# Transposing only the filled rows of an expert's tokens, and the last LayerNorm spread over three engines

## The chip, the cores and the metric

One core of a Trainium2 chip. The metric is device microseconds from start to end of one launch; the profile is one execution of the same program. TensorE multiplies and transposes, VectorE, ScalarE and GpSimd work elementwise, SyncE issues most DMAs.

## What is computed

One inference step of a decoder layer for 1024 prompt tokens and 64 sample tokens: a projection, three token mixers, a LayerNorm, a mixture of 16 experts, and a second LayerNorm. The change touches the last two:

```python
xp = _layer_norm(alpha * xp + _moe(xp, *moe_w), ln2_w[l], ln2_b[l])
...
def _layer_norm(x, w, b):
    mu = mean(x); var = mean((x - mu) ** 2)
    return (x - mu) * rsqrt(var + LN_EPS) * w + b
...
# _moe: each token goes to the top 2 experts of its top group
h = silu(t @ w_gate[e]) * (t @ w_up[e])      # 1024 -> 256
y = h @ w_down[e]                            # 256 -> 1024, weighted and summed over the token's 2 experts
```

All is float32. There are 1088 tokens, held as 9 tiles of 128 rows, the last of 64.

## The kernel before

Stages follow one another: projection, maxima, attention, merge, output projection with the first LayerNorm (`mix_`), routing (`route_`), experts (`moe_`), and the final stage (`final_`). In each, every engine runs its own program, and semaphores order them. An engine's instructions start in their written order; a wait holds all that stands behind it.

**Experts.** Each expert has 192 slots for tokens (CAP), in two parts: 128 rows and 64 rows. For each expert GpSimd gathers both parts by indirect DMA into `xg`, TensorE transposes them (`turn`, line 2509) in four quarters of four transposes, alternating between the two PSUM banks 2 and 3, ScalarE copies each quarter to `xgt` (L2556), TensorE multiplies by the gate and up weights (`ups`, L2519), ScalarE and VectorE form the hidden values (L2561, L2596, L2598), TensorE multiplies by the down weights (`downs`, L2529), VectorE and ScalarE copy the two parts of the result out (L2601, L2568), and GpSimd scatters them. A quarter covers two blocks of 128 columns, each as part 0 and then part 1. Both transposes are full 128 x 128 operations; rows 64 to 127 of part 1 were set to zero once (L2588), and TensorE waits for that. TensorE's order is: ups of expert e, turn of expert e+1, downs of expert e. Turn q waits until ScalarE has copied quarter q-2. The counts of LEAD are only offsets that make these waits positive. The weights come by DMA from SyncE's queue, double buffered.

**Final stage.** SyncE loads the two LayerNorm parameters and the expert outputs of a tile pairwise (`pair`, six buffers). ScalarE scales the first output by its router weight (L2644), VectorE adds the residual (L2652) and the second output (L2655), takes the statistics (L2658, L2660) and adds epsilon (L2662, `ve2`). GpSimd computes the power -1/2 (L2636). VectorE then makes two passes over the tile: L2667 subtracts the mean and multiplies by the weight, L2670 multiplies by the root and adds the bias. SyncE stores the tile. VectorE handles tiles strictly one after another.

Of the kernel before, what the change touches and what calls it, by code (L numbers as in the profile page):

```python
# [16 lines left out]
ALU = mybir.AluOpType  # L17
ACT = mybir.ActivationFunctionType
AX = mybir.AxisListType

P = 128
D = 1024
# [4 lines left out]
NT = PT + 1  # L27
# [19 lines left out]
CAP = 192  # L47
# [28 lines left out]
def rows(t):  # L76
    return P if t < PT else ND
# [122 lines left out]
def phase(k, tag, sbs, sems):  # L200

    nc, st = k.nc, ExitStack()
    b = {n: st.enter_context(nc.sbuf_tensor(f"{tag}_{n}", shape, I32 if n in INDICES else F32R if n in PARTS else F32)) for n, shape in sbs.items()}
    s = {n: nc.alloc_semaphore(f"{tag}_{n}") for n in sems}
    k.used += s.values()
    return st, b, s
# [2197 lines left out]
def experts(k, most, ew, ews):  # L2404
# [5 lines left out]
    nc, io = k.nc, k.io  # L2410
# [1 line left out]
    st, b, s = phase(k, "moe", dict(idx_all=[P, 2, NE, 2], idx_from=[P, 2, 2], idx_to=[P, 2, 2], xg=[P, 2, 2, D], xgt=[P, 2, KD, CAP],  # L2412
                                    sg=[P, 2, CAP], hid=[P, 2, CAP], y_out=[P, 2, 2, D]),
                     ["turned", "xt_copied", "up_mm", "sg_done", "silu_done", "hid_done", "down_mm", "y0_done", "y1_done",
                      "idx_zeroed", "xg_zeroed", "idx_loaded", "idx_copied", "pool_at", "y_stored", "y_free"]
                     + [f"{n}{i}" for n in ("gathered",) for i in range(2)])
    LEAD = {"xt_copied": 2, "turned": 8, "up_mm": 4, "hid_done": 2, "down_mm": 4, "y0_done": 1, "y1_done": 1, "y_free": 2}
    parts = [(0, P), (P, CAP - P)]
# [1 line left out]
    def after(name, count):  # L2420

        return count + LEAD.get(name, 0)
# [8 lines left out]
    with st, nc.Block() as block:  # L2431
# [67 lines left out]
        @block.tensor  # L2499
        def _(pe):  # L2500
            def turn(rnd, g, h, x):

                pe.wait_ge(s[f"gathered{x}"], h * 32 + 32)
                for q in range(TURN):
                    pe.wait_ge(s["xt_copied"], g * TURN + after("xt_copied", q - 1))
                    for kk in (2 * q, 2 * q + 1):
                        for j, (p0, n) in enumerate(parts):
                            c0 = (kk % 2) * 2 * P + p0
                            mm = nc.tensor.transpose(k.ps[2 + q % 2][:, c0:c0 + P], b["xg"][:, x, j, kk * P:(kk + 1) * P], k.c("ident"))
                    mm.then_inc(s["turned"], 1)  # L2510

            def ups(g, h, x):
                pe.wait_ge(ews[f"wgu_loaded{x}"], h * 32 + 32)
                pe.wait_ge(s["xt_copied"], g * TURN + after("xt_copied", TURN))
                for fh in range(2):
                    pe.wait_ge(s["hid_done"], g * 2 + after("hid_done", fh - 1))
                    for c0, wt in ((0, ew["wg"]), (CAP, ew["wu"])):
                        for kk in range(KD):
                            mm = nc.tensor.matmul(k.ps[fh][:, c0:c0 + CAP], wt[:, x, kk, fh * P:(fh + 1) * P], b["xgt"][:, x, kk, :], start=(kk == 0), stop=(kk == KD - 1))  # L2519
                    mm.then_inc(s["up_mm"], 1)  # L2520

            def downs(g, h, x):
                pe.wait_ge(ews[f"wd_loaded{x}"], h * 16 + 16)
                pe.wait_ge(s["hid_done"], g * 2 + after("hid_done", 2))
                for j, (p0, n) in enumerate(parts):
                    pe.wait_ge(s[f"y{j}_done"], g + after("y0_done", 0))
                    for half in range(2):
                        for c in range(2):
                            mm = nc.tensor.matmul(k.ps[4 + 2 * j + half][0:n, :], b["hid"][:, c, p0:p0 + n], ew["wd"][:, x, c, half * 512:(half + 1) * 512], start=(c == 0), stop=(c == 1))  # L2529
                    mm.then_inc(s["down_mm"], 1)  # L2530

            def one_round(rnd):
                G, HH = rnd * NE, rnd * (NE // 2)

                def pair(i, last):
                    ups(G + i * 2, HH + i, 0)
                    turn(rnd, G + i * 2 + 1, HH + i, 1)
                    downs(G + i * 2, HH + i, 0)
                    ups(G + i * 2 + 1, HH + i, 1)
                    if not last:  # L2540
                        turn(rnd, G + i * 2 + 2, HH + i + 1, 0)
                    downs(G + i * 2 + 1, HH + i, 1)

                pe.wait_ge(s["xg_zeroed"], 1)
                turn(rnd, G, HH, 0)
                with pe.Fori(0, NE // 2 - 1) as i:
                    pair(i, False)
                pair(NE // 2 - 1, True)
            all_rounds(pe, one_round)

        @block.scalar
        def _(act):
            def copies(g, x):
                for q in range(TURN):
                    act.wait_ge(s["turned"], g * TURN + after("turned", q + 1))
                    nc.scalar.copy(b["xgt"][:, x, 2 * q:2 * q + 2, :], k.ps[2 + q % 2][:, :].rearrange("p (k c) -> p k c", k=2)[:, :, 0:CAP]).then_inc(s["xt_copied"], 1)  # L2556

            def sigmoids(g):
                for fh in range(2):
                    act.wait_ge(s["up_mm"], g * 2 + after("up_mm", fh + 1))  # L2560
                    nc.scalar.activation(b["sg"][:, fh, :], k.ps[fh][:, 0:CAP], ACT.Sigmoid).then_inc(s["sg_done"], 1)  # L2561

            def second_rows(g, x):

                n = CAP - P
                act.wait_ge(s["down_mm"], g * 2 + after("down_mm", 2))
                act.wait_ge(s["y_free"], g + after("y_free", -1))
                nc.scalar.copy(b["y_out"][0:n, x, 1, :], k.psum[0:n, 6:8, :].rearrange("p b c -> p (b c)")).then_inc(s["y1_done"], 1)  # L2568

            def one_round(rnd):  # L2570
                G = rnd * NE

                def pair(i, last):
                    for x in range(2):
                        sigmoids(G + i * 2 + x)
                        if not (last and x == 1):
                            copies(G + i * 2 + (x + 1), 1 - x)
                        second_rows(G + i * 2 + x, x)

                copies(G, 0)  # L2580
                with act.Fori(0, NE // 2 - 1) as i:
                    pair(i, False)
                pair(NE // 2 - 1, True)
            all_rounds(act, one_round)

        @block.vector
        def _(dve):
            nc.vector.memset(b["xg"][CAP - P:P, :, 1, :], 0.0).then_inc(s["xg_zeroed"], 1)  # L2588

            def one_round(rnd):  # L2590
                with dve.Fori(0, NE // 2) as i:
                    for x in range(2):
# [12 lines left out]
def combine_norm(k, x1, weight):  # L2605

    nc, io = k.nc, k.io
    RB = 6
    st, b, s = phase(k, "final", dict(l2w=[P, D], l2b=[P, D], stats2=[P, 12], mv2=[P, NT, 2], ve2=[P, NT], rstd2=[P, NT], pair=[P, RB, 2, D]),
                     ["ln2_par", "row1_scaled", "sum1", "sum2", "st2", "mv2_done", "ve2_done", "rs2", "y_mul", "y_done", "y_stored"]  # L2610
                     + [f"rows_loaded{i}" for i in range(RB)])
    with st, nc.Block() as block:  # L2612
        @block.sync
# [16 lines left out]

        @block.gpsimd
        def _(pool):
            for t in range(NT):
                r = rows(t)
                pool.wait_ge(s["ve2_done"], t + 1)
                nc.gpsimd.tensor_tensor(b["rstd2"][0:r, t:t + 1], b["ve2"][0:r, t:t + 1], k.c("minus_half", r, 0, 1), ALU.pow).then_inc(s["rs2"], 1)  # L2636

        @block.scalar
        def _(act):
            for t in range(NT):  # L2640
                r = rows(t)
                act.wait_ge(s[f"rows_loaded{t % RB}"], 16 * (t // RB + 1))
                row = b["pair"][0:r, t % RB, 0, :]
                nc.scalar.activation(row, row, ACT.Copy, scale=weight[0:r, 0, t:t + 1]).then_inc(s["row1_scaled"], 1)  # L2644

        @block.vector
        def _(dve):
            def add(t):
# [12 lines left out]
                dve.wait_ge(s["mv2_done"], t + 1)  # L2661
                nc.vector.tensor_scalar(b["ve2"][0:r, t:t + 1], b["mv2"][0:r, t, 1:2], EPS, None, ALU.add).then_inc(s["ve2_done"], 1)  # L2662

            def weigh(t):
                r = rows(t)
                x = x1[0:r, t, :]
                nc.vector.scalar_tensor_tensor(x, x, b["mv2"][0:r, t, 0:1], b["l2w"][0:r, :], ALU.subtract, ALU.mult).then_inc(s["y_mul"], 1)  # L2667
                dve.wait_ge(s["y_mul"], t + 1)
                dve.wait_ge(s["rs2"], t + 1)  # L2669
                nc.vector.scalar_tensor_tensor(x, x, b["rstd2"][0:r, t:t + 1], b["l2b"][0:r, :], ALU.mult, ALU.add).then_inc(s["y_done"], 1)  # L2670

            for t in range(NT):
                add(t)
                if t == 0:
                    dve.wait_ge(s["ln2_par"], 32)
                weigh(t)


def build(nc, io):
    with ExitStack() as stack:  # L2680
# [51 lines left out]
        with ExitStack() as es:  # L2732
            ew = {"wg": left(es, "expert_gate_w", [P, 2, KD, FE]), "wu": left(es, "expert_up_w", [P, 2, KD, FE]), "wd": left(es, "expert_down_w", [P, 2, 2, D])}
            ews = {f"{n}{x}": nc.alloc_semaphore(f"expert_{n}{x}") for n in ("wgu_loaded", "wd_loaded") for x in range(2)}
            route(k, weight, most, ew, ews)
            experts(k, most, ew, ews)
        combine_norm(k, x1, weight)


# [21 lines left out]
```

## Time and profile before

| | us |
|---|---|
| median of 3 runs | 1871.56 (1867.48 to 1871.8) |
| the profiled execution's own time | 1871.8 |
| its span in the trace | 1870.0 |
| TensorE busy in the span | 1558.4 |
| VectorE busy | 582.3 |
| ScalarE busy | 370.7 |
| GpSimd busy | 284.9 |

The expert stage lies between about 1456 and 1790 us of the span, the final stage from 1792 to the end. The table's busy times are sums over stages with different limits; what a stage waits for is read from the rows of that stage. PE is TensorE's matmul, PEld its weight load, DVE VectorE, ACT ScalarE, POOL GpSimd, SP SyncE. A shape like 64\*128 64x64 reads: stationary operand of 64 rows by 128 columns, moving operand of 64 rows by 64 columns. A matmul's shown duration contains its pipeline, so consecutive ones overlap in the rows; the step from start to start is what one costs. Durations of other engines contain a wait that comes after their start.

### The profile page before, as it was taken

Reading aid. Unit: us, or ns where it says so; the run is one execution under the profiler, and the core shown is the slowest. Engines: PE = TensorE matmul, PEld = TensorE weight load, DVE = VectorE, ACT = ScalarE, POOL = GpSimd, SP = SyncE. Lnnn points to the kernel's source line nnn. Section 1 sums busy time; section 2 is a strip of 40 time slices with the busy share of each in tenths; the row PEclk is TensorE's granted clock in tenths of the full one; section 3 lists DMA queues with packets and bytes.
Section 4 is the critical chain, followed back from the end, with each engine's and each line's share of the span. In section 5 each row is a group of like instructions: output and inputs, shape, how many; then the busy total and the mean of one; then the engine's idle time right before and its main releaser. Section 6 shows DMA issues by size and latency. Waiting matters only on the chain. (4 is left out here: it accounts for less than half of the span.)

```text
span 1870.0 us, 20980 instructions
## 1 busy us (share of the span) xinstructions
PE 1558.4 (83%) x8066; PEld 1179.3 (63%) x8066; DVE 582.3 (31%) x1360; ACT 370.7 (20%) x634; POOL 284.9 (15%) x345
## 2 busy tenths in 40 slices
PE   2899988997999999587799987989980899999900
PEld 2799988997979799454344434644550677777600
DVE  4123102212223130287433534722223011111148
ACT  2421212311212211210133322201010121212120
POOL 3312100010010000022012210004233212222011
PEclk9899999987999999788799998999875899999955
DMA  6144474334232144810000006640214577786361
GB/s 172 37 147 149 134 124 136 117 85 122 72 112 69 47 80 163 260 29 2 24 1 6 23 17 237 190 159 19 82 57 127 157 248 235 237 255 226 108 253 73
DMA packets 201651, 223.96 MB, mean 120 GB/s; under 512 B 61864, under 2 KB 171496, under 8 KB 199804
## 3 DMA queue, kind: packets, MB, share of 16 engines
q1 hardware_dynamic: 191596, 189.17, 33.7%
q0 software_dynamic: 9968, 33.61, 5.6%
q8 instruction: 57, 0.93, 0.2%
q14 instruction: 30, 0.25, 0.0%
HBM read 163.60 MB, written 60.21 MB: 120 GB/s over the span
## 5 line engine op out<-in xcount | busy, mean ns | idle before, releaser
L1282 PE MATMUL psum<-proj_x_hi,proj_w_hi 128*128 128x362 f32 (+1 forms) x1056 | 363.0, 344 | 4.2 <-DVE proj_w_lo L1404 2.5
L1282 PE MATMUL psum<-proj_x_lo,proj_w_hi 128*128 128x362 f32 (+1 forms) x1056 | 353.7, 335 | 0.0
L1282 PE MATMUL psum<-proj_x_hi,proj_w_lo 128*128 128x362 f32 (+1 forms) x1056 | 353.1, 334 | 0.0
L1282 PEld LDWEIGHTS psum<-proj_x_hi,proj_w_hi 128*128 128x128 f32 x1056 | 205.8, 195 | 9.8 <-issue 3.4
L1282 PEld LDWEIGHTS psum<-proj_x_lo,proj_w_hi 128*128 128x128 f32 x1056 | 205.6, 195 | 0.0
L1282 PEld LDWEIGHTS psum<-proj_x_hi,proj_w_lo 128*128 128x128 f32 x1056 | 205.0, 194 | 0.0
L1404 DVE TENSOR_TENSOR proj_w_lo<-proj_w_raw,proj_w_hi 128x1024 fp32r<-128x1024 f32 x44 | 53.9, 1226 | 316.8 <-ACT proj_w_hi L1315 316.7
L2194 PE MATMUL psum<-mix_w_o,y_t 128*128 128x512 f32 (+1 forms) x288 | 128.1, 607 | 6.1 <-DMA mix_w_o<-in_w_out 6.1
L2529 PE MATMUL psum<-expert_down_w,moe_hid 128*128 128x512 f32 (+1 forms) x256 | 114.9, 596 | 1.2 <-issue 1.2
L1990 PE MATMUL psum<-attn_probs,z_values 128*128 128x512 f32 (+3 forms) x288 | 106.9, 494 | 5.2 <-POOL attn_probs L2028 3.4
L2093 PE MATMUL psum<-branches_t,merge_branch_w 128*128 128x362 f32 (+1 forms) x288 | 90.4, 477 | 21.3 <-DMA merge_branch_w<-in_w_branch 21.3
L2194 PEld LDWEIGHTS psum<-mix_w_o,y_t 128*128 128x128 f32 (+1 forms) x288 | 54.2, 190 | 78.2 <-issue 71.5
L1344 ACT ACTIVATE proj_sig<-psum,proj_bias 128x362 f32<-128x362 f32 (+1 forms) x72 | 40.4, 564 | 284.9 <-PE psum L1282 271.8
L2519 PEld LDWEIGHTS psum<-moe_xgt,expert_gate_w 128*128 128x128 f32 x512 | 83.2, 190 | 13.1 <-issue 13.1
L2093 PEld LDWEIGHTS psum<-branches_t,merge_branch_w 128*128 128x128 f32 x288 | 55.7, 194 | 55.5 <-DMA branches_t<-branch_scratch 21.4
L2519 PE MATMUL psum<-moe_xgt,expert_gate_w 128*128 128x192 f32 x512 | 90.1, 329 | 0.7 <-ACT moe_xgt L2556 0.7
L2519 PE MATMUL psum<-moe_xgt,expert_up_w 128*128 128x192 f32 x512 | 88.4, 326 | 0.0
L2519 PEld LDWEIGHTS psum<-moe_xgt,expert_up_w 128*128 128x128 f32 x512 | 84.1, 190 | 0.0
L2009 ACT ACTIVATE attn_probs<-psum 128x1024 f32<-128x1024 f32 (+3 forms) x72 | 55.9, 776 | 122.8 <-PE psum L1977 122.8
L2529 PEld LDWEIGHTS psum<-expert_down_w,moe_hid 128*128 128x128 f32 (+1 forms) x256 | 39.3, 163 | 64.7 <-issue 64.7
L1990 PEld LDWEIGHTS psum<-attn_probs,z_values 128*128 128x128 f32 x288 | 46.8, 190 | 51.1 <-issue 44.8
L2596 DVE TENSOR_TENSOR moe_sg<-moe_sg,psum 128x192 f32<-128x192 f32 x32 | 11.4, 355 | 211.2 <-ACT moe_sg L2561 211.2
(433 smaller groups left out, 1926.9 us busy)
## 6 DMA issues: line engine op xcount, KB each, us to landing
proj_w_raw<-in_w_in SPq DMA_DIRECT2D x43, 512.0 KB, 4.6
expert_gate_w<-in_moe_w_gate SPq DMA_DIRECT2D x16, 1024.0 KB, 9.0
expert_up_w<-in_moe_w_up SPq DMA_DIRECT2D x16, 1024.0 KB, 11.3
expert_down_w<-in_moe_w_down SPq DMA_DIRECT2D x16, 1024.0 KB, 5.4
merge_sig<-gate_scratch SPq DMA_DIRECT2D x24, 544.0 KB, 4.0
gate_scratch<-proj_sig SPq DMA_DIRECT2D x48, 181.0 KB, 1.9
final_pair<-expert_rows SPq DMA_DIRECT2D x8, 1024.0 KB, 11.2
feature_scratch<-proj_feat SPq DMA_DIRECT2D x13, 512.0 KB, 3.0
```

The source lines that it names most:

```text
L1282: mm = nc.tensor.matmul(k.ps[u % RING][:, 0:w], b[wt][:, x % 2, kk, :], b[xx][:, kk, a0:a0 + w], start=(kk == 0 and i == 0), stop=(kk == K ...
L1344: nc.scalar.activation(b["sig"][:, nsig % SIG, 0:w], ps[:, 0:w], ACT.Identity, bias=b["bias"][:, x:x + 1]).then_inc(s["evac_done"], 1)
L1404: nc.vector.tensor_tensor(b["w_lo"][:, x % 2], b["w_raw"][:, x % RAW], b["w_hi"][:, x % 2].bitcast(F32), ALU.subtract).then_inc(s["w_lo_do ...
L1990: mm = nc.tensor.matmul(O(g, e)[:, q0 - 512 * c:q1 - 512 * c], values_of(kind, 2 * hp + e, j), b["probs"][:, u % PR, e, 0:q1 - q0], start= ...
L2009: nc.scalar.activation(b["probs"][:, u % PR, :, 0:q1 - q0], k.psum[:, 2 * (u % 2):2 * (u % 2) + 2, 0:q1 - q0], ACT.Exp).then_inc(s["exped" ...
L2093: mm = nc.tensor.matmul(k.ps[u % 8][:, 0:w], b["branch_w"][:, g % RING, kk, :], br_all[:, 2 * m + kk, a0:a0 + w], start=(kk == 0), stop=(k ...
L2194: mm = nc.tensor.matmul(k.ps[2 * (t % 2) + half][0:r, :], y[:, kk, t * P:t * P + r], b["w_o"][:, kk, half * 512:(half + 1) * 512], start=( ...
L2519: mm = nc.tensor.matmul(k.ps[fh][:, c0:c0 + CAP], wt[:, x, kk, fh * P:(fh + 1) * P], b["xgt"][:, x, kk, :], start=(kk == 0), stop=(kk == K ...
L2529: mm = nc.tensor.matmul(k.ps[4 + 2 * j + half][0:n, :], b["hid"][:, c, p0:p0 + n], ew["wd"][:, x, c, half * 512:(half + 1) * 512], start=( ...
L2596: nc.vector.tensor_tensor(b["sg"][:, fh, :], b["sg"][:, fh, :], k.ps[fh][:, 0:CAP], ALU.mult).then_inc(s["silu_done"], 1)
```

## The change

Experts: the transposes of part 1 take only its 64 rows (stationary 64 x 128, moving identity 64 x 64) and put out 64 columns. The blocks in PSUM lie next to each other, so ScalarE copies 384 contiguous elements. The zeroing of `xg` and TensorE's wait for it are gone.

Final stage: VectorE computes -mean x root for each row (`shift`), ScalarE applies root and shift to the tile in one pass (`xh2`), VectorE multiplies by the weight (`weigh`), GpSimd adds the bias (`bias`). VectorE's order becomes add(t), shift(t-1), weigh(t-2); ScalarE's scale_row(t), normalise(t-1); GpSimd's root(t), bias(t-2). VectorE waits for the parameters before the first tile.

```diff
@@ turn, on TensorE
-                            c0 = (kk % 2) * 2 * P + p0
-                            mm = nc.tensor.transpose(k.ps[2 + q % 2][:, c0:c0 + P], b["xg"][:, x, j, kk * P:(kk + 1) * P], k.c("ident"))
+                            c0 = (kk % 2) * CAP + p0
+                            mm = nc.tensor.transpose(k.ps[2 + q % 2][:, c0:c0 + n], b["xg"][0:n, x, j, kk * P:(kk + 1) * P], k.c("ident", n, 0, n))
...
-                pe.wait_ge(s["xg_zeroed"], 1)
@@ copies, on ScalarE
-                    nc.scalar.copy(b["xgt"][:, x, 2 * q:2 * q + 2, :], k.ps[2 + q % 2][:, :].rearrange("p (k c) -> p k c", k=2)[:, :, 0:CAP]).then_inc(s["xt_copied"], 1)
+                    nc.scalar.copy(b["xgt"][:, x, 2 * q:2 * q + 2, :].rearrange("p k c -> p (k c)"), k.ps[2 + q % 2][:, 0:2 * CAP]).then_inc(s["xt_copied"], 1)
@@ experts, on VectorE
-            nc.vector.memset(b["xg"][CAP - P:P, :, 1, :], 0.0).then_inc(s["xg_zeroed"], 1)
@@ combine_norm, on GpSimd
+            def bias(t):
+                r = rows(t)
+                pool.wait_ge(s["y_mul"], t + 1)
+                nc.gpsimd.tensor_tensor(x1[0:r, t, :], x1[0:r, t, :], b["l2b"][0:r, :], ALU.add).then_inc(s["y_done"], 1)
+
             for t in range(NT):
                 r = rows(t)
                 pool.wait_ge(s["ve2_done"], t + 1)
                 nc.gpsimd.tensor_tensor(b["rstd2"][0:r, t:t + 1], b["ve2"][0:r, t:t + 1], k.c("minus_half", r, 0, 1), ALU.pow).then_inc(s["rs2"], 1)
+                if t >= 2:
+                    bias(t - 2)
+            bias(NT - 2)
+            bias(NT - 1)
@@ combine_norm, on ScalarE
-            for t in range(NT):
+            def scale_row(t):
...
+            for t in range(NT + 1):
+                if t < NT:
+                    scale_row(t)
+                if t >= 1:
+                    r = rows(t - 1)
+                    x = x1[0:r, t - 1, :]
+                    act.wait_ge(s["shift_done"], t)
+                    nc.scalar.activation(x, x, ACT.Identity, bias=b["shift2"][0:r, t - 1:t], scale=b["rstd2"][0:r, t - 1:t]).then_inc(s["xh2"], 1)
@@ combine_norm, on VectorE
+            def shift(t):
+
+                r = rows(t)
+                dve.wait_ge(s["rs2"], t + 1)
+                nc.vector.scalar_tensor_tensor(b["shift2"][0:r, t:t + 1], b["mv2"][0:r, t, 0:1], -1.0, b["rstd2"][0:r, t:t + 1], ALU.mult, ALU.mult).then_inc(s["shift_done"], 1)
+
             def weigh(t):
                 r = rows(t)
                 x = x1[0:r, t, :]
-                nc.vector.scalar_tensor_tensor(x, x, b["mv2"][0:r, t, 0:1], b["l2w"][0:r, :], ALU.subtract, ALU.mult).then_inc(s["y_mul"], 1)
-                dve.wait_ge(s["y_mul"], t + 1)
-                dve.wait_ge(s["rs2"], t + 1)
-                nc.vector.scalar_tensor_tensor(x, x, b["rstd2"][0:r, t:t + 1], b["l2b"][0:r, :], ALU.mult, ALU.add).then_inc(s["y_done"], 1)
-
-            for t in range(NT):
-                add(t)
-                if t == 0:
-                    dve.wait_ge(s["ln2_par"], 32)
-                weigh(t)
+                dve.wait_ge(s["xh2"], t + 1)
+                nc.vector.tensor_tensor(x, x, b["l2w"][0:r, :], ALU.mult).then_inc(s["y_mul"], 1)
+
+            dve.wait_ge(s["ln2_par"], 32)
+            for t in range(NT + 2):
+                if t < NT:
+                    add(t)
+                if 1 <= t <= NT:
+                    shift(t - 1)
+                if t >= 2:
+                    weigh(t - 2)
```

## Rows read from the trace of the kernel before

**Rows 1.** The page's chain that ended last, share of the span by engine.

```profile
DVE 2%; issue 1%; POOL 1%; DMA 0%; POOLq 0%; ACT 0%; SPq 0%; DVEq 0%
```

**Rows 2.** Busy us by stretches; at the end granted clock, DMA share, GB/s.

```profile
67.00:68.00 1.00, 1.00 (x8) 0.74 (x7) 0.00 (x0) 0.00 (x0) 0.00 (x0) 1.00 0.00 0
...
516.00:520.00 4.00, 4.00 (x31) 2.62 (x29) 0.00 (x0) 0.00 (x0) 0.00 (x0) 1.00 0.00 0
...
1461.00:1770.00 309.00, 305.46 (x1507) 229.21 (x1508) 41.05 (x79) 62.38 (x115) 60.80 (x88) 1.00 0.69 217
...
1790.00:1870.00 80.00, 0.00 (x0) 0.00 (x0) 58.97 (x72) 10.35 (x9) 13.72 (x9) 0.50 0.47 180
```

**Rows 3.** Groups by line, expert stage: busy us, mean ns | idle before.

```profile
L2509 PE MATMUL psum<-const,moe_xg 128*128 128x128 f32 x256 | 35.5, 285 | 42.6 <-DMA moe_xg<-x_scratch,moe_idx_from 40.6
...
L2556 ACT COPY moe_xgt<-psum 128x384 f32<-128x384 f32 x64 | 29.4, 480 | 54.1 <-PE psum L2509 52.5
```

**Rows 4.** Instructions in order of time, one turn: start us, us, engine, line.

```profile
1550.65 2.26 PE L2509 MATMUL psum<-const,moe_xg 128*128 128x128 f32 x16
...
1551.29 0.92 ACT L2556 COPY moe_xgt<-psum 128x384 f32<-128x384 f32 x2
...
1551.82 0.85 PEld L2509 LDWEIGHTS psum<-const,moe_xg 128*128 128x128 f32 x8 [0.37 <-ACT moe_xgt L2556]
...
1552.75 7.18 PE L2529 MATMUL psum<-expert_down_w,moe_hid 128*128 128x512 f32 x16
...
1572.46 7.18 PE L2529 MATMUL psum<-expert_down_w,moe_hid 128*128 128x512 f32 x16
```

**Rows 5.** In order of time, TensorE in the projection stage, transposes one by one.

```profile
67.52 0.27 PE L1267 MATMUL psum<-const,proj_x_in 128*128 128x128 f32 x1
...
67.72 0.27 PE L1267 MATMUL psum<-const,proj_x_in 64*128 64x64 f32 x1
...
67.93 0.33 PE L1267 MATMUL psum<-const,proj_x_in 128*128 128x128 f32 x1
```

**Rows 6.** In order of time, TensorE in another part of the projection stage.

```profile
516.25 0.40 PE L523 MATMUL psum<-const,side_x_fox 64*32 64x128 f32 x2
516.59 0.63 PE L523 MATMUL psum<-side_fk_t,side_q_f 128*32 128x128 f32 x4
```

**Rows 7.** In order of time, the second tile of the final stage.

```profile
1809.06 1.22 DVE L2652 SCALAR_TENSOR_TENSOR x<-x,final_pair 128x1024 f32<-128x1024 f32 x1
...
1813.20 0.15 DVE L2662 TENSOR_SCALAR final_ve<-final_mv 128x1 f32<-128x1 f32 x1
1813.27 1.28 DVE L2667 SCALAR_TENSOR_TENSOR x<-x,final_mv,final_l2w 128x1024 f32<-128x1024 f32 x1
1813.43 1.52 POOL L2636 TENSOR_TENSOR final_rstd<-final_ve,const 128x1 f32<-128x1 f32 x1 [5.67 <-DVE final_ve L2662]
...
1816.26 1.22 DVE L2652 SCALAR_TENSOR_TENSOR x<-x,final_pair 128x1024 f32<-128x1024 f32 x1
```

**Rows 8.** In order of time, GpSimd without and with VectorE beside it.

```profile
34.44 1.00 POOL L1485 TENSOR_TENSOR proj_x_lo<-proj_x_full,proj_x_hi 128x384 fp32r<-128x384 f32 x1 [17.96 <-ACT proj_x_hi L1329]
...
43.21 1.23 DVE L1404 TENSOR_TENSOR proj_w_lo<-proj_w_raw,proj_w_hi 128x1024 fp32r<-128x1024 f32 x1 [0.77 <-ACT proj_w_hi L1315]
43.27 2.04 POOL L1485 TENSOR_TENSOR proj_x_lo<-proj_x_full,proj_x_hi 128x384 fp32r<-128x384 f32 x1
```

**Rows 9.** In order of time, VectorE without and with GpSimd before it.

```profile
1291.33 0.81 DVE L2226 TENSOR_SCALAR mix_x_res<-mix_x_res,mix_mv,mix_rstd 128x1024 f32<-128x1024 f32 x1
...
1292.52 2.34 POOL L2256 TENSOR_TENSOR x<-mix_x_res,mix_lw 128x1024 f32<-128x1024 f32 x1
1292.58 2.83 DVE L2226 TENSOR_SCALAR mix_x_res<-mix_x_res,mix_mv,mix_rstd 128x1024 f32<-128x1024 f32 x1 [0.44 <-POOL mix_rstd L2247]
```

**Rows 10.** Groups by line, final stage: busy us, mean ns | idle before.

```profile
L2644 ACT ACTIVATE final_pair<-final_pair,expert_weight 128x1024 f32<-128x1024 f32 x8 | 9.2, 1150 | 34.0 <-DMA final_pair<-expert_rows 34.0
```

**Rows 11.** In order of time, the last VectorE instruction.

```profile
1865.41 1.27 DVE L2670 SCALAR_TENSOR_TENSOR x<-x,final_rstd,final_l2b 64x1024 f32<-64x1024 f32 x1 [0.51 <-POOL final_rstd L2636]
```

More of the change, by code:

```diff
@@ L2414, in experts @@
                      ["turned", "xt_copied", "up_mm", "sg_done", "silu_done", "hid_done", "down_mm", "y0_done", "y1_done",
-                      "idx_zeroed", "xg_zeroed", "idx_loaded", "idx_copied", "pool_at", "y_stored", "y_free"]
+                      "idx_zeroed", "idx_loaded", "idx_copied", "pool_at", "y_stored", "y_free"]
                      + [f"{n}{i}" for n in ("gathered",) for i in range(2)])
@@ L2608, in combine_norm @@
     RB = 6
-    st, b, s = phase(k, "final", dict(l2w=[P, D], l2b=[P, D], stats2=[P, 12], mv2=[P, NT, 2], ve2=[P, NT], rstd2=[P, NT], pair=[P, RB, 2, D]),
-                     ["ln2_par", "row1_scaled", "sum1", "sum2", "st2", "mv2_done", "ve2_done", "rs2", "y_mul", "y_done", "y_stored"]
+    st, b, s = phase(k, "final", dict(l2w=[P, D], l2b=[P, D], stats2=[P, 12], mv2=[P, NT, 2], ve2=[P, NT], rstd2=[P, NT], shift2=[P, NT], pair=[P, RB, 2, D]),
+                     ["ln2_par", "row1_scaled", "sum1", "sum2", "st2", "mv2_done", "ve2_done", "rs2", "shift_done", "xh2", "y_mul", "y_done", "y_stored"]
                      + [f"rows_loaded{i}" for i in range(RB)])
```

## Prediction

> **What bounds the kernel now.** I read the chain that ended last first [rows 1]: nearly all of it lies in the final stage, so VectorE sets the end there; what precedes is bound stage by stage. The change touches two stages, and the busy time by stretches [rows 2] says what limits each. In the expert stage TensorE is busy 305.46 of 309 us at granted clock 1.00 (the 2.4 GHz level) and DMA for 0.69: whatever TensorE's order grows or shrinks by there is on the path. In the final stage VectorE is busy 58.97 of 80 us, ScalarE 10, GpSimd 14.
>
> In the expert stage the change edits the transposes of line 2509: 256 of them, 16 experts with 16 each [rows 3]. One turn, read in order of time [rows 4]: first transpose at 1550.65, first down-projection matmul at 1552.75, so 2.10 us; the third quarter waits 0.37 us for ScalarE's first copy out of PSUM. The rest is 16 steps in 1.73 us, 0.108 us each. The next expert's down-projection starts at 1572.46, a period of 19.71 us with no other wait in it.
>
> In the final stage I followed one tile [rows 7]: L2652 starts at 1809.06, the small ve2 operation ends at 1813.35, L2667 runs from 1813.27 to 1814.55, GpSimd's power L2636 ends at 1814.95, L2670 follows, and the next tile starts at 1816.26. The period is 7.20 us, nine times.
>
> **Turns of the experts: what a step costs.** Half of the transposes lose the 64 zero rows: 64 rows by 64 columns instead of 128 by 128, in strict alternation with full ones. Fewer columns look cheaper, but this kernel already alternates just these shapes in its projection stage [rows 5]: full at 67.52, 64-row at 67.72, full at 67.93. That is a step of 0.20 into the small shape and 0.21 out of it (0.405 for both), against 0.108 between equal ones, with the clock granted in full there too [rows 2]. So a change of shape costs about 0.10 us, more than all that the fewer columns could save. Elsewhere, where the column width stays and the rows change [rows 6], two 64-row matmuls hold TensorE from 516.25 to 516.59, again more than two steps of 0.108.
>
> A new turn has 16 such steps (eight into, eight out of the small shape, the last one into the down projection): 16 x 0.2025 = 3.24 us. Does ScalarE hold it longer? The first quarter's fourth transpose would start at 0.61 us, and its copy can be done at 0.61 + 0.31 + 0.48 = 1.40, before the third quarter's turn at 1.62; the second copy is done at 2.21, before 2.43. So 0.37 us of old wait disappears into the steps, and the turn costs 3.24 - 2.10 = 1.14 us more. There are 16 turns, 15 in the saturated stream and one ahead of it, whose copies gate the first expert: 16 x 1.14 = +18.2 us. Bounds: if only the shape's columns counted, the small step would be half, 0.054, the turn at best 8 x 0.054 = 0.43 us shorter, -7 us in all; if the step is 0.21 everywhere, +20 us. I take the rows of the same two shapes.
>
> "TensorEngine Tiling (Array Packing)" of the Trainium skill, Key Properties, says that a change of tiling mode drains TensorE; the trace agrees (0.20 against 0.108). "TensorE: Matmul & The Clock Gate" of the Trainium skill, Back-to-back issue gap, lists about 60 cycles for up to 64 columns and 134 for 128; by that alone each small transpose would get cheaper, and this stage would gain some 7 us.
>
> The copies of L2556 [rows 3] keep 384 elements a partition, now in one piece, 0.48 us either way. The removed memset gives nothing: the wait of 40.6 us before the first transpose is ended by the gather's DMA [rows 3]; were that not its cover, a memset of 64 x 2048 elements would be worth some 2 us.
>
> **Final stage, order.** VectorE loses the second pass L2670 (1.27 us [rows 11]) and gets a 128x1 product (0.15, as L2662 [rows 7]); L2667 becomes a plain product (1.23 us, as the same form at 43.21 [rows 8]); ScalarE gets a 128x1024 pass (1.15 us, as L2644 [rows 10]); GpSimd gets a 128x1024 addition (2.34 us, as the product of that form at 1292.52 [rows 9]). VectorE alone would gain some 1.2 us per tile.
>
> But ScalarE is in order: scale_row(t+1) stands behind the pass of tile t-1, and that one waits for shift(t-1), which VectorE issues after add(t). So add(t+1) waits from shift's end for 2 x 1.15 + 0.1 = 2.4 us, of which only 1.2 is covered by weigh. Counting from E, the end of ve2(t): shift ends at E+0.08 (L2667 too starts 0.07 after L2662's start [rows 7]), add(t+1) may start at E+2.5; its L2652 takes 1.22, and E follows 3.07 after its end, as from 1810.28 to 1813.35 before: period 6.8 us at best, a gain of 0.4 per tile.
>
> **Final stage, GpSimd against VectorE.** GpSimd, given work at the same time, doesn't share. A VectorE product with two SBUF inputs ran 43.21 to 44.44 undisturbed while GpSimd's 1.00 us operation, issued at 43.27, took 2.04 [rows 8]: it stood still until VectorE had ended. L2636 does the same here, ending 0.40 us after L2667 each time [rows 7]. The reverse is shown by a VectorE tensor_scalar [rows 9]: 0.81 us alone, 2.83 us when GpSimd's 2.34 us product had started 0.06 us before; it ended 0.55 us after GpSimd, so 0.25 of its own time was hidden. No row shows L2652's form (two SBUF inputs) waiting so. Between no wait and a whole one I take the whole one, since that form is blocked and blocks in the other direction.
>
> "SBUF — State Buffer" of the Trainium skill, section SBUF: two separate sides, calls the shared port pair an exclusive lock, held for the whole instruction by whichever starts first, for a VectorE operation with two SBUF inputs against a GpSimd one that reads SBUF; the trace agrees where it has a case.
>
> Then, per tile: weigh E to E+1.22; the power of tile t, blocked by it, ends at E+1.64; the addition runs E+1.67 to E+4.03. It starts in the gap in which VectorE waits for ScalarE, ahead of add(t+1) at E+2.5. L2652 ends at 4.03 + 1.22 - 0.25 = E+5.0 instead of E+3.7, E follows 3.07 later: period 8.07 us against 7.20. The first two tiles have no weigh: add(1) starts 4.21 us after the first (as L2667 after L2652 [rows 7]), add(2) one period of 6.8 later, at 11.0, where before it was 14.4, two periods: 3.4 us ahead. The six periods to add(8) lose 6 x 0.87 = 5.2. So ve2(8) ends 1.8 us later than before.
>
> The drain then: before, 2.98 us from ve2(8) to the last result (1866.68 [rows 11]). Now after E: weigh(6), the power E+1.6, addition 6 E+1.7 to 4.0, shift(8) and weigh(7) behind it to E+5.4, addition 7 to E+7.8, weigh(8) to E+8.8, addition 8 to E+11.2: +8.2 us. Two other orders in the drain give E+10.7 to 11.3. If no VectorE operation waits for GpSimd, ve2(8) ends 4.21 + 7 x 6.8 + 4.29 = 56.1 us into the stage and the drain at 8.9 after it (three GpSimd additions one behind the other), 65.0 against 64.9 before: the two cancel. Sum for the stage: +1.8 + 8.2 = +10.0, bounds 0 and +11. Should a table load of about 1.3 us come in front of ScalarE's new pass, it costs that once at most.
>
> The early wait on ln2_par costs nothing: the parameters are issued ahead of the row pairs. SyncE now waits for y_done(0) before it fetches tile 7, some 17 us into the stage, while add(7) comes after 50: hidden.
>
> **Sum.** 1871.8 (the profiled execution's own time, 1870.0 its span, 0.24 us above the median 1871.56) + 18.2 + 10.0 = 1900.0 us. What this kernel's measurement can tell from no change is about 0.3%, 5.6 us.
>
> **The rivals.**
> - *VectorE doesn't wait for GpSimd.* 1871.8 + 18.2 + 0 = 1890. For it: no row has VectorE's form on the waiting side. Against it: every overlap that the rows do show is a full wait [rows 7 to 9]. Chance 0.10.
> - *No price for the change of shape, the lock alone.* 1871.8 - 4 + 10 = 1878, near the bound of no change. Against it stand [rows 5, 6]. 0.03.
> - *Neighbours don't matter (the other side).* Each operation costs its own duration whatever runs before or beside it: turns -7, final stage 0, 1865, faster. It decides where a step averages under 2.10/16 = 0.131 us; the rows of these shapes say 0.20. 0.03.
> - *The clock falls in the looser turns.* TensorE would run steps, and part of the down projection after them, at 1.2 GHz; one microsecond lost more per turn is 16 us, so above 1915. Against it: the 4 us from 516 on, where such changes of shape stand [rows 2, 6], ran at granted 1.00. 0.02.
>
> **How the numbers follow.** The forecast, both mechanisms at their full price, has 0.80; 0.02 is left for other slower cases. Its own range, with steps of 0.19 to 0.21 and the drain from +6 to +9, is 1894 to 1905. The asked range takes in the second case: 1886 to 1907. Slower is 0.80 + 0.10 + 0.02 + 0.02 = 0.94; the lock alone, which lies at the bound, counts as same, 0.03; faster 0.03.
>
> **What would show it.** L2509's turn from first transpose to first down matmul: 3.2 us, and an expert period of 20.85 (wrong below 2.2). ScalarE's copies no longer hold the loads. In the final stage L2652's mean duration rises from 1.22 to about 2.5 (lock) or stays (first rival, then GpSimd's additions take over 2.4); the period is 8.1 or 6.8; the last result comes about 11 us after ve2(8). The forecast fails if the alternation in the new turn is dearer or cheaper than in the projection stage, for instance because loads can be pulled ahead there, or if GpSimd gets to its addition before the vector engine's weigh ends.

## The result, and the profile after

The changed kernel took 1920.49 us (median of 4 runs, 1918.3 to 1921.75), the kernel before 1870.32 (4 runs, 1867.48 to 1871.8). The ratio is 1.0261, with a 95% interval of 1.0246 to 1.0275: 2.6% slower, some 50 us. The forecast was 1900 with a range to 1907: the sign was right, the size was not. The profiled execution has an own time of 1916.25 us, 44.45 more than the 1871.8 of the one before; its span is 1914.5.

The chain that ended last still lies in the final stage and is VectorE's; ScalarE has come onto it beside VectorE [rows 1]:

```profile
DVE 3%; ACT 1%; DMA 0%; POOL 0%; issue 0%; POOLq 0%; SPq 0%; DVEq 0%
```

Busy time by stretches, columns as in [rows 2]:

```profile
1461.00:1770.00 309.00, 309.00 (x1344) 213.90 (x1343) 36.96 (x70) 57.87 (x104) 54.53 (x80) 0.96 0.66 208
1694.30:1697.70 3.40, 3.40 (x5) 1.51 (x5) 0.00 (x0) 0.48 (x1) 0.00 (x0) 0.50 1.02 285
...
1840.00:1915.00 75.00, 0.00 (x0) 0.00 (x0) 57.33 (x69) 18.44 (x16) 33.58 (x18) 0.50 0.34 131
```

In the expert stage TensorE is busy for every one of 309 us, and yet got 1344 matmuls done where it had done 1507 [rows 2]. So busy time hides the loss here, and the count shows it. The granted clock is 0.96 instead of 1.00, and the second line says where: behind some turns it stands at 0.50, the 1.2 GHz level, for 3.4 us. In the final stage GpSimd's busy time has grown by the additions, and VectorE is busy for 76% of the stretch, against 74% in [rows 2], though it has less to do: part of that time is waiting inside an instruction.

The groups of the expert stage [rows 3], one shape to a line:

```profile
L2529 PE MATMUL psum<-expert_down_w,moe_hid 128*128 128x512 f32 x128 | 70.6, 702 | 1.2 <-issue 1.2
...
L2509 PE MATMUL psum<-const,moe_xg 128*128 128x128 f32 x120 | 38.5, 321 | 0.0
L2509 PE MATMUL psum<-const,moe_xg 64*128 64x64 f32 x120 | 32.8, 273 | 0.0
```

The full transposes, whose work is untouched, take 321 ns where all 256 took 285 [rows 3]. The first turn lies ahead of this stretch, so each form has 120 and not 128.

In order of time, TensorE in a turn [rows 4] and the down projection behind it; two neighbouring turns, and single transposes out of the first:

```profile
1669.34 3.70 PE L2509 MATMUL psum<-const,moe_xg 128*128 128x128 f32 x16
1669.54 0.27 PE L2509 MATMUL psum<-const,moe_xg 64*128 64x64 f32 x1
1669.74 0.33 PE L2509 MATMUL psum<-const,moe_xg 128*128 128x128 f32 x1
1670.00 0.27 PE L2509 MATMUL psum<-const,moe_xg 64*128 64x64 f32 x1
1670.20 0.33 PE L2509 MATMUL psum<-const,moe_xg 128*128 128x128 f32 x1
1672.96 0.70 PE L2529 MATMUL psum<-expert_down_w,moe_hid 128*128 128x512 f32 x1
...
1690.68 3.70 PE L2509 MATMUL psum<-const,moe_xg 128*128 128x128 f32 x16
1694.30 8.95 PE L2529 MATMUL psum<-expert_down_w,moe_hid 128*128 128x512 f32 x16
```

The turn lasts from 1669.34 to 1672.96, 3.62 us instead of 2.10, with no wait for ScalarE in it. From start to start a step into the small shape is 0.20 us (69.34 to 69.54, 69.54 to 69.74 out of it), but the full transpose that follows the change holds the next one off for 0.26 (69.74 to 70.00). And the down projection behind 1694.30 takes 8.9 us, not the 7.2 of its neighbour: that is the stretch at half clock.

The final stage, one tile in order of time [rows 7]; line 2666 is the old 2652:

```profile
1851.75 1.22 DVE L2688 TENSOR_TENSOR x<-x,final_l2w 128x1024 f32<-128x1024 f32 x1
1851.85 1.53 POOL L2638 TENSOR_TENSOR final_rstd<-final_ve,const 128x1 f32<-128x1 f32 x1 [6.15 <-DVE final_ve L2676]
1851.87 1.24 ACT L2658 ACTIVATE x<-x,final_shift,final_rstd 128x1024 f32<-128x1024 f32 x1 [4.43 <-DVE final_shift L2682]
1853.02 1.14 ACT L2650 ACTIVATE final_pair<-final_pair,expert_weight 128x1024 f32<-128x1024 f32 x1
1853.35 2.34 POOL L2633 TENSOR_TENSOR x<-x,final_l2b 128x1024 f32<-128x1024 f32 x1
1854.19 2.58 DVE L2666 SCALAR_TENSOR_TENSOR x<-x,final_pair 128x1024 f32<-128x1024 f32 x1 [1.22 <-ACT final_pair L2650]
...
1862.26 2.59 DVE L2666 SCALAR_TENSOR_TENSOR x<-x,final_pair 128x1024 f32<-128x1024 f32 x1 [1.21 <-ACT final_pair L2650]
```

This is the order that the forecast wrote down. VectorE idles 1.2 us for ScalarE, GpSimd's addition starts in that gap, and VectorE's next product takes 2.58 us where it took 1.22, ending 1.08 us after the addition. The period is 8.07 us.

Between the two profiled executions (44.45 us), going by start and end of each stage: the experts start 5.2 us earlier (1451.92 against 1457.12; that is no effect of the change, as the first transpose stands anywhere between 1451.9 and 1459.8 in the traces of all these kernels, with the zeroing and without); from the first transpose to the start of the last expert's down projection it takes 351.9 instead of 311.75, +40.2; the first product to the last result of the final stage takes 74.6 instead of 64.9, +9.7. Inside the +40.2: 15 turns at 3.63 instead of 2.10, and a first down matmul that takes 0.10 more, are +24.5; seven stretches at half clock (at 1516.8, 1561.2 and on, one in 44.4 us, behind every second turn), each with 1.6 us more for the down projection, are +11; the first expert is 4 longer.

### The profile page after: what moved, and what is told of

The parts are those of the page before. It is cut to its first block and busy times, and to the rows that moved or that the text cites. A ratio compares the mean times of both kernels' runs of the same rounds, so it can differ in the third digit from the quotient of the medians.

```text
span 1914.5 us, 20989 instructions
## 1 busy us (share of the span) xinstructions
PE 1598.2 (83%) x8066; PEld 1190.4 (62%) x8066; DVE 582.0 (30%) x1359; ACT 382.1 (20%) x643; POOL 304.3 (16%) x354
## 5 line engine op out<-in xcount | busy, mean ns | idle before, releaser
L2529 PE MATMUL psum<-expert_down_w,moe_hid 128*128 128x512 f32 (+1 forms) x256 | 127.9, 650 | 1.2 <-issue 1.2
L2509 PE MATMUL psum<-const,moe_xg 128*128 128x128 f32 (+1 forms) x256 | 61.3, 305 | 40.5 <-DMA moe_xg<-x_scratch,moe_idx_from 40.5
L2529 PEld LDWEIGHTS psum<-expert_down_w,moe_hid 128*128 128x128 f32 (+1 forms) x256 | 43.7, 182 | 72.7 <-issue 71.6
```

The lines of the kernel that those rows point to most:

```text
L2509: mm = nc.tensor.transpose(k.ps[2 + q % 2][:, c0:c0 + n], b["xg"][0:n, x, j, kk * P:(kk + 1) * P], k.c("ident", n, 0, n))
```

## Experiments

Each ran in 3 rounds beside the kernel before. In the first four that one took 1872.65 us (median of 17), in the other four 1872.29 (median of 31).

**1. The expert part alone.** The hunks of `experts` (one of them is shown), with the final stage as before:

```diff
-                            c0 = (kk % 2) * 2 * P + p0
-                            mm = nc.tensor.transpose(k.ps[2 + q % 2][:, c0:c0 + P], b["xg"][:, x, j, kk * P:(kk + 1) * P], k.c("ident"))
+                            c0 = (kk % 2) * CAP + p0
+                            mm = nc.tensor.transpose(k.ps[2 + q % 2][:, c0:c0 + n], b["xg"][0:n, x, j, kk * P:(kk + 1) * P], k.c("ident", n, 0, n))
```

> Only the expert part of the change; the final stage is that of before. My theory now, from the trace of after: each turn costs 3.63 us instead of 2.10 and the down projection behind it starts 0.10 us later, 16 times, some 26 us; and the granted clock falls to 0.50 for 3.4 us behind every second turn, 8 times 1.6 us, some 13 us. So this kernel should be 40 us slower than before, 1910 us, with the same eight falls. Rival: the expert part costs the 18 us that I forecast and the remaining 30 come from the final stage or from the two together: 1889 us.

Measured: 1911.82 us, ratio 1.0218 (1.0183 to 1.0254), some 39 us. The stage shows all that the whole change showed in it: turns of 3.63 us, a down projection of 8.9 us behind every second turn, seven times (eight were expected). Its clock in such a stretch, and over the stage; the first row gives 0.59 and not 0.50 because the fall begins 0.6 us into the window:

```profile
1723.40:1726.80 3.40, 3.40 (x6) 1.56 (x6) 0.00 (x0) 0.48 (x1) 0.00 (x0) 0.59 1.02 335
...
1480.00:1800.00 320.00, 320.00 (x1374) 218.34 (x1374) 38.20 (x71) 59.27 (x106) 56.43 (x82) 0.96 0.64 203
```

**2. The final part alone**, `combine_norm` as changed and `experts` as before:

```diff
-                nc.vector.scalar_tensor_tensor(x, x, b["rstd2"][0:r, t:t + 1], b["l2b"][0:r, :], ALU.mult, ALU.add).then_inc(s["y_done"], 1)
+                nc.gpsimd.tensor_tensor(x1[0:r, t, :], x1[0:r, t, :], b["l2b"][0:r, :], ALU.add).then_inc(s["y_done"], 1)
```

(and the rest of that hunk).

> Only the final stage's part of the change; the experts are those of before. Theory: the period of a tile is 8.07 us from the third on and the last result comes 11.1 us after the last ve2, so 10 us slower than before, 1880 us. Rival, if the two parts help or hurt one another: more than 15 or less than 5.

Measured: 1881.17 us, ratio 1.005 (1.0035 to 1.0066), stage 74.60 us. The lines say which engine pays:

```profile
L2669 DVE SCALAR_TENSOR_TENSOR x<-x,final_pair 128x1024 f32<-128x1024 f32 (+1 forms) x9 | 19.2, 2133 | 37.2 <-ACT final_pair L2653 37.2
...
L2636 POOL TENSOR_TENSOR x<-x,final_l2b 128x1024 f32<-128x1024 f32 (+1 forms) x9 | 21.0, 2337 | 2.4 <-DVE x L2691 2.4
```

GpSimd's addition keeps its 2.34; VectorE's product is at a mean of 2.13 (three at 1.22, six at 2.6). The two parts, +39.2 and +8.5 by the medians, make 47.7 of the whole's 50.2. The difference is within the intervals of the runs, so nothing shows that they act on each other, and the miss lies in the first. The stage, 74.60 us, is that of the whole change (74.6) to 0.02 us.

**3. Fewer changes of shape.** The same 16 transposes, the two full ones of a quarter ahead of its two small ones, so 8 changes instead of 16:

```diff
-                    for kk in (2 * q, 2 * q + 1):
-                        for j, (p0, n) in enumerate(parts):
+                    for j in (0, 1):
+                        p0, n = parts[j]
+                        for kk in (2 * q, 2 * q + 1):
```

> The expert part alone, but in each quarter the two full transposes come first and the two 64-row ones behind them: 8 changes of shape in a turn instead of 16, the same matmuls. If the change of shape is what costs, and a full transpose behind one costs 0.055 us more until the next load, a turn takes about 2.55 us (per quarter 0.16 + 0.20 + 0.08 + 0.20): 16 x 0.55 = 9 us slower than before, 1879 us, plus 13 if the clock still falls behind every second turn. Rival, each 64-row transpose costs 0.2 us wherever it stands, because of its rows or columns: turns above 3.1 us, 1897 us or more.

Measured: 1881.5 us, ratio 1.0058 (1.004 to 1.0075): three quarters of the loss of experiment 1 are gone with the order alone. One turn in order of time, then the clock over the stage:

```profile
1674.19 2.55 PE L2510 MATMUL psum<-const,moe_xg 128*128 128x128 f32 x16
1674.19 0.27 PE L2510 MATMUL psum<-const,moe_xg 128*128 128x128 f32 x1
1674.30 0.27 PE L2510 MATMUL psum<-const,moe_xg 128*128 128x128 f32 x1
1674.50 0.27 PE L2510 MATMUL psum<-const,moe_xg 64*128 64x64 f32 x1
1674.61 0.48 PE L2510 MATMUL psum<-const,moe_xg 64*128 64x64 f32 x2
1676.67 0.70 PE L2530 MATMUL psum<-expert_down_w,moe_hid 128*128 128x512 f32 x1
```

```profile
1475.00:1765.00 290.00, 290.00 (x1362) 205.09 (x1362) 38.18 (x71) 58.34 (x106) 56.31 (x81) 1.00 0.72 224
```

(The row at 1674.61 merges a small transpose and the full one behind it, which starts at 1674.77.) The turn is 2.48 us. From start to start, full to full is 0.11 (0.16 right behind a small one), full to small 0.20, small to small 0.11, and small to full 0.15: half the columns save nothing. So this kernel had nothing to win from the smaller shape, at whatever price the changes come. That the expected 2.55 us is so near is in part luck: of its four terms the small-to-small one was set at 0.08 and the last at 0.20.

In the stream, with turns of 2.48 us, the clock stays at 1.00. The first expert is slower here too: 18.05 us from its first transpose to the second turn, where the kernel before takes 14.69. That is 3.4 us that the expectation hadn't.

**4. The changed turn in two halves.** All 16 changes are kept, but TensorE runs half a turn, half the down projection, the other half of each:

```diff
-                    turn(rnd, G + i * 2 + 1, HH + i, 1)
-                    downs(G + i * 2, HH + i, 0)
+                    for half in range(2):
+                        turn(rnd, G + i * 2 + 1, HH + i, 1, (2 * half, 2 * half + 1))
+                        downs(G + i * 2, HH + i, 0, (half,))
```

(and so for the pair's other turn).

> The expert part with all 16 transposes in the order of after, but two quarters before the first part of the down projection and two between its parts: the same changes of shape, no stretch of them longer than 1.8 us. If the clock falls because TensorE is loosely used for 3.6 us on end, the falls vanish and only the steps remain: 26 us slower than before, 1896 us. Rival, the falls come from the share of loose work over the whole stage, or from something else in the stage: they stay, 1910 us.

Measured: 1898.83 us, ratio 1.0147 (1.0111 to 1.0183). In order of time, and the clock over the stage:

```profile
1690.81 3.70 PE L2531 MATMUL psum<-expert_down_w,moe_hid 128*128 128x512 f32 x8
1694.35 1.86 PE L2509 MATMUL psum<-const,moe_xg 128*128 128x128 f32 x8
1696.13 3.65 PE L2531 MATMUL psum<-expert_down_w,moe_hid 128*64 128x512 f32 x8
1699.71 2.87 PE L2519 MATMUL psum<-moe_xgt,expert_gate_w 128*128 128x192 f32 x16
```

```profile
1478.00:1800.00 322.00, 320.76 (x1444) 225.61 (x1444) 39.95 (x76) 61.48 (x111) 58.53 (x84) 1.00 0.66 205
```

The changes of shape cost what they did, 2 x 1.78 us, and the down projection its 3.54 + 3.58. But the clock is 1.00 throughout, and the kernel is 13 us faster than experiment 1. That separates the two: seven falls at 1.6 to 1.7 us each are 11 to 12 of these 13 us. What lets the clock fall in this stage is one unbroken stretch of 3.6 us made of alternating transposes, not their number. It is not the whole condition, since only every second turn is followed by a fall. And no run has 3.6 us of equal transposes on end, so these experiments don't say whether the changes of shape or the transposes themselves are what counts.

**5. The bias addition on VectorE**, the rest of the new final stage kept (experts as before, as in all that follow):

```diff
-                nc.gpsimd.tensor_tensor(x1[0:r, t, :], x1[0:r, t, :], b["l2b"][0:r, :], ALU.add).then_inc(s["y_done"], 1)
...
+                dve.wait_ge(s["y_mul"], t + 1)
+                nc.vector.tensor_tensor(x, x, b["l2b"][0:r, :], ALU.add).then_inc(s["y_done"], 1)
```

> The experts of before; the final stage of after, but VectorE adds the bias itself, so that GpSimd has only the power. If GpSimd's addition holding the shared port is what cost 10 us, the first VectorE operation of a tile is 1.22 us again, a period lasts 6.8 to 7.2 us and the stage takes as long as before within 2 us: 1872 us. Rival, the order of ScalarE (a tile's scaling behind the pass of the tile two before) or the longer drain costs the 10 us: they stay, 1880 us.

Measured: 1868.16 us, ratio 0.9979 (0.9966 to 0.9991). The stage takes 62.7 us, the period is 6.71. VectorE does one operation more in each tile than in experiment 2 and is 1.36 us a tile quicker: the addition fills the gap in which it had waited for ScalarE.

**6. GpSimd equally long busy, without reading SBUF.** In place of the addition it zeroes a spare tile; the output leaves out the bias:

```diff
-                nc.gpsimd.tensor_tensor(x1[0:r, t, :], x1[0:r, t, :], b["l2b"][0:r, :], ALU.add).then_inc(s["y_done"], 1)
+                pool.wait_ge(s["y_done"], t)
+                nc.gpsimd.memset(b["spare"][0:r, :], 0.0).then_inc(s["y_done"], 1)
```

> The experts of before; the final stage of after, but in place of the bias addition GpSimd zeroes a spare tile for about as long (128 x 2816, some 2.2 us) and the bias is not added. This leaves GpSimd as busy and every wait as it is, but its operation reads nothing from SBUF. Port theory: VectorE's first operation of a tile does not wait, 1.22 us instead of 2.58, period 6.8, stage equal to before within 2 us, 1871 us. Rival, VectorE is held by GpSimd being busy, or by the semaphores behind it: still 2.5 us and a period of 8.1, 1880 us.

Measured: 1871.78 us, ratio 0.9995 (0.9982 to 1.0009). In order of time:

```profile
1821.05 2.44 POOL L2637 MEMSET final_spare<- 128x2816 f32 x1
1821.90 1.23 DVE L2670 SCALAR_TENSOR_TENSOR x<-x,final_pair 128x1024 f32<-128x1024 f32 x1 [1.21 <-ACT final_pair L2654]
...
1828.61 1.23 DVE L2670 SCALAR_TENSOR_TENSOR x<-x,final_pair 128x1024 f32<-128x1024 f32 x1 [1.21 <-ACT final_pair L2654]
```

GpSimd has worked for 0.85 us when VectorE's product starts, just as in the changed kernel (0.84), and the product takes its 1.23. The period is 6.71 us and the stage 64.6, against 64.9 before. So GpSimd being busy, or its semaphore coming late, does not stop VectorE; something does that the addition has and the zeroing has not. Both write SBUF, only the addition reads it. "SBUF — State Buffer" of the Trainium skill, Who interferes with whom, says this of a VectorE instruction with two SBUF inputs: it contends with a GpSimd instruction that reads SBUF, and not with one that only writes it. Experiments 2 and 6 agree, 2.58 against 1.23 us.

**7. ScalarE one tile further ahead** with the scaling of the row pairs, the bias back on GpSimd, to close VectorE's gap:

```diff
+            scale_row(0)
             for t in range(NT + 1):
-                if t < NT:
-                    scale_row(t)
+                if t + 1 < NT:
+                    scale_row(t + 1)
```

> The experts of before; the final stage of after, with GpSimd's addition, but ScalarE scales the rows one tile further ahead, so that VectorE need not wait for it. Then VectorE goes on to the next tile right behind weigh and mostly meets GpSimd's addition with its statistics, which read one input. Theory: period 6.2 to 7.0, limited by the port (some 3.9 us of VectorE and 2.9 of GpSimd a tile), stage 58 to 64 us and so 2 to 8 us less than in the run with the final part alone: 1873 us. Rival, the order of ScalarE has no part in it: period 8.1, 1880 us.

Measured: 1875.09 us, ratio 1.0019 (1.0004 to 1.0034); the period is 7.37, where 6.2 to 7.0 was expected, and the stage 67.9 us, where 58 to 64 was. In order of time:

```profile
1827.71 1.22 DVE L2670 SCALAR_TENSOR_TENSOR x<-x,final_pair 128x1024 f32<-128x1024 f32 x1
1828.17 2.96 POOL L2636 TENSOR_TENSOR x<-x,final_l2b 128x1024 f32<-128x1024 f32 x1
1828.96 3.24 DVE L2673 SCALAR_TENSOR_TENSOR x<-final_pair,expert_weight,x 128x1024 f32<-128x1024 f32 x1
```

The gap is gone, the first product runs in 1.22, and GpSimd, issued within it, stands until it has ended (2.96 instead of 2.34). Then the lock changes hands: the second product takes 3.24 us. The wait had only been moved from one product to the next, by 2.0 us instead of 1.4.

**8. Both**, the bias on VectorE and ScalarE ahead:

> The experts of before; bias on VectorE and ScalarE one tile ahead: VectorE is then the only bound of the final stage, 1.22 + 1.28 + 1.65 + 0.1 + 2 x 1.23 = 6.7 us a tile and up to 0.4 for the power's turn at the port. 9 tiles in 61 to 64 us against 65 before: 1868 to 1871 us, at most just faster than before. Rival, the split over three engines gains a whole pass of VectorE (1.3 us a tile, 11 us): 1860.

Its edit is that of experiments 5 and 7 together. Measured: 1868.76 us, ratio 0.9985 (0.9973 to 0.9998). The stage is 60.05 us, 4.8 less than before, the period 6.67, with no idle time of VectorE left in it. It and experiment 5 are the only ones faster than the kernel before, by a small 0.15 to 0.2%; the two can't be told apart.

## Why the prediction was wrong

**The step that failed** is the price of the turns, 16 x 1.14 = +18.2 us. Experiment 1 measures it at about 39. Three things are missing from it, in the order of size:

- *The clock* (+11). The forecast named the rival "the clock falls in the looser turns" with a place (the down projection behind a turn), a price and a bound (above 1915), and gave it 0.02. It came true in every second turn. The evidence held against it was that a stretch with changes of shape ran at 1.00 for 4 us [rows 2, 6]. But there the shape changes some 6 times in the 4 us, not 16 times in 3.6. A whole turn in this form stood in no row, and experiments 3 and 4, whose stretches of transposes are of 2.48 and 1.78 us, show no fall. The trace of the kernel before had better witnesses, and they speak for the rival. In several places the profile shows TensorE busy throughout, and yet it loses its clock, behind small matmuls. Two of them are shown: the work before the first is 64 matmuls of one single shape from 378.06 on; before the second it is 2.4 us of small matmuls of several shapes from 559.34 on (this fall is in nine of the ten traces; in that of experiment 3 it is missing).

```profile
378.06 6.03 PE L439 MATMUL psum<-side_kcv,side_w_cmp 64*64 64x48 f32 x64
...
375.00:381.78 6.78, 6.78 (x64) 6.56 (x63) 0.00 (x0) 0.56 (x1) 3.04 (x6) 1.00 1.03 234
381.78:388.61 6.83, 6.83 (x38) 6.74 (x36) 0.00 (x0) 0.00 (x0) 2.15 (x4) 0.50 0.33 34
...
555.00:562.69 7.69, 7.69 (x46) 6.78 (x45) 4.61 (x24) 0.77 (x2) 0.56 (x1) 1.00 0.15 50
562.69:566.10 3.41, 3.41 (x13) 3.41 (x13) 1.06 (x4) 0.33 (x3) 0.00 (x0) 0.50 0.00 0
```

The first fall comes 3.7 us after the small matmuls began, without one change of shape among them. So 0.02 was too little by what the trace already showed.

- *The steps* (+7: a turn of 3.63 instead of 3.24 and a down projection 0.10 later, 15 times). Seven of the 16 steps, those from a full transpose that has a change behind and before it, cost 0.26, not 0.2025. The projection stage doesn't alternate strictly, as the forecast says it does: there two full transposes stand between small ones, and none has a change both before and behind it. The hint stood in [rows 5]: the transpose at 67.93, behind the change, has 0.33 where its neighbours have 0.27, and the next full one starts at 68.09, 0.16 later and not 0.11. I read the starts up to the change and not what comes behind it. It is also in the 512-column matmul behind the turn, which takes 0.70 us, 0.10 more than in the kernel before. The step count, 16, was right, and so was the sign; the price of the pair is 0.46, not 0.405.
- *The first expert* (+3, and the clock again). The turn ahead of the stream was counted with 1.14 us; it took 6.33 us instead of 4.19, and the first up projections 12.4 instead of 10.5, 4.1 in all. The clock explains it. In the changed kernel and, below, in the one before:

```profile
1458.30:1462.10 3.80, 3.80 (x12) 3.80 (x13) 0.00 (x0) 1.11 (x1) 2.07 (x3) 0.50 0.40 107
```

```profile
1461.00:1464.00 3.00, 2.69 (x16) 2.70 (x17) 0.00 (x0) 1.45 (x2) 1.91 (x3) 1.00 0.14 22
```

TensorE had idled 40 us for the gather in both. Before, 3.9 us after its first transpose the clock was at 1.00; in the changed kernel it was at 0.50 for 10.2 us.

18.2 + 11 + 7 + 3 = 39, against the 40.2 between the profiled executions. That the clock's part and the steps' part are of this size is shown by experiment 4; that of the first expert is only read from the traces.

**The lower bound of the same step** was wrong too, though it didn't decide: "if only the shape's columns counted, the small step would be half". Experiment 3 has small transposes side by side at 0.11 us, as dear as full ones.

**What held.** ScalarE's copies no longer hold the turn, and a copy in one piece costs 479 ns as before (480). The memset's removal is worth nothing that can be seen. In the final stage the mechanism stood: the gap for ScalarE (1.2), the addition in it, the product that waits whole (2.58, forecast 2.5), a period of 8.07, the last result 10.97 us after ve2(8) against 11.2, and +9.7 us in the sum against +10.0. That the period is met to 0.01 us is luck: the addition ends 0.11 us earlier than forecast (3.92 us behind ve2, not 4.03), and the product ends 1.08 us behind it, not 0.97. The rival in which VectorE doesn't wait is refuted by experiment 2, and experiment 6 against 2 shows that GpSimd's being busy is not the cause; that its reading is, rests on what the addition and the zeroing differ in. In the drain shift(8), with 64 results, stands behind a whole addition, as written:

```profile
1901.76 2.33 POOL L2633 TENSOR_TENSOR x<-x,final_l2b 128x1024 f32<-128x1024 f32 x1
1901.82 2.29 DVE L2682 SCALAR_TENSOR_TENSOR final_shift<-final_mv,final_rstd 64x1 f32<-64x1 f32 x1 [0.44 <-POOL final_rstd L2638]
```

## What to carry to other kernels

Making a transpose smaller pays nothing on TensorE if it then alternates with another shape: count changes of shape, not columns, and group equal shapes where they must be mixed. When a change makes a stretch of TensorE's stream loose (small operations one behind the other), price the clock too. Look for the longest unbroken stretch that it makes so, and search the whole trace before for places where the clock fell while TensorE was busy, whatever their shapes. If no row speaks against it, keep the half clock as a real rival. Work for an idle GpSimd that reads SBUF isn't free beside VectorE's products with two SBUF inputs; a gap in VectorE's own stream may hold the same operation at 1.2 us instead of 2.3.

## What was not expected of the hardware

- A change of shape leaves a trace one matmul further: after it a full transpose holds off the next for 0.26 us if that one changes again, and 0.16 if it doesn't (0.11 without a change before it), and a 512-column matmul takes 0.70 instead of 0.60 us. The change of shape need not be the reason: in the turn of the kernel before [rows 4] the transpose at 1551.82, of the same shape as all others but behind the wait for ScalarE, also has 0.33 us and the next one 0.16 later. The weight loads show what both have in common. In a stream of equal shapes a transpose's load starts one step ahead of it, 0.11 us (1551.307 for the transpose at 1551.414). Behind a change it starts with it (1669.535 for that at 1669.538 in the changed kernel), and so it does behind the wait (1551.817 for 1551.819).
- A stretch of alternating transposes of 3.6 us, in which the profile shows TensorE busy at 100%, is followed by 3.4 us at 1.2 GHz, behind every second turn; turns of 2.5 and stretches of 1.8 us are not. Why every second one stays open; and the kernel before has a fall behind 2.4 us of other small matmuls, so nothing here makes 2.5 us a safe length. That the clock rises later after an idle time when the first work is of this kind was seen in all four kernels with small transposes (9.6 to 10.4 us after the first one, against 3.1 to 3.7 in the other six), and was not tried by itself.
- "TensorE: Matmul & The Clock Gate" of the Trainium skill, Back-to-back issue gap, lists about 60 cycles for up to 64 columns and 134 for 128. These are gaps of matmuls by themselves; for pairs of weight load and matmul, as here, the same section says that both together set the spacing. Experiment 3 shows no gain for these fp32 transposes, 0.11 us either way, which fits the second and not the first. By the two listed figures alone, 128 transposes would gain 128 x 74 cycles at 2.4 GHz, an estimate of 3.9 us, and not the 7 of the prediction.
